# Merge tiles of the pooling branch: five of them moved behind the last block's gates, on rotating PSUM pairs

## Time and profile before

| | before |
|---|---|
| time, median of 3 | 1339.87 us (1339.74 to 1340.09) |
| profiled execution, slowest core | span 1355.5 us (cores 1346.2 to 1355.5) |
| TensorE matmul busy | 1194.9 us, 88% |
| VectorE busy | 1038.3 us, 77% |
| ScalarE busy | 655.7 us, 48% |
| chain that ended last | PE 58%, issue 16%, ACT 10%, DVE 10%, DMA 5% |
| 446 to 480 us (one block) | PE 29.8, DVE 31.1, ACT 31.1 us busy, granted clock 1.00 |
| 510 to 544 us (last block) | PE 24.6, DVE 26.9, ACT 27.2 us busy, clock 0.85 |
| 567 to 606 us (second merge) | PE 35.7, DVE 15.7, ACT 7.2 us busy, clock 0.94, DMA share 0.99 |

### The profile page before, as it was taken

One profiled execution on the slowest core, in us unless ns is written; L12 is line 12 of the kernel. 1 busy time (PEld: TensorE's weight loads), 2 busy tenths in 40 slices (PEclk: granted clock), 3 DMA queues, 4 the chain that ended last, 5 costly groups with the idle time before them and its releaser, 6 DMA issues.

```text
span 1355.5 us, 17233 instructions; the slowest of 8 cores (1346.2 to 1355.5 us)
## 1 busy us (share of the span) xinstructions
PE 1194.9 (88%) x5458; PEld 546.8 (40%) x5538; DVE 1038.3 (77%) x817; ACT 655.7 (48%) x821; POOL 231.4 (17%) x370
## 2 busy tenths in 40 slices
PE   7789999899888886899997886788878999999997
PEld 1543344344333332334443443344423444444443
DVE  0579799548999988734554999999999999999322
ACT  1662233589899998213564575322344444453100
POOL 0141222000000000201112322222111233322000
PEclk9798888899999998899998997999989999999999
DMA  9937324254444342893433446667366677765322
GB/s 292 311 78 167 88 56 117 51 147 121 119 128 118 94 110 70 161 219 101 141 140 83 116 97 126 106 127 147 66 109 121 107 128 122 123 113 87 93 94 93
DMA packets 68551, 165.72 MB, mean 122 GB/s; under 512 B 13792, under 2 KB 15216, under 8 KB 66416
## 3 DMA queue, kind: packets, MB, share of 16 engines
q0 software_dynamic: 32576, 67.65, 32.3%
q1 hardware_dynamic: 28976, 95.40, 20.7%
q10 hardware_dynamic: 6912, 1.58, 0.6%
HBM read 166.42 MB, written 34.35 MB: 148 GB/s over the span
## 4 chain that ended last, share of the span: by engine, by line
PE 58%; issue 16%; ACT 10%; DVE 10%; DMA 5%; ACTq 0%; SPq 0%; DVEq 0%; POOL 0%; another core or an unknown queue 0%; POOLq 0%
PE psum L454 15%; PE psum L777 11%; PE psum L754 6%; PE psum L769 6%; DVE arena L1412 5%; PE psum L490 3%; DMA arena<-t1S 3%; PE psum L736 3%; PE psum L628 2%; PE psum L608 2%; PE psum L726 2%; ACT arena L1099 2%; PE psum L597 2%; PE psum L617 2%; PE psum L465 1%
## 5 line engine op out<-in xcount | busy, mean ns | idle before, releaser
L1412 DVE SCALAR_TENSOR_TENSOR arena<-arena 128x1024 f32<-128x1024 f32 x358 | 437.8, 1279 | 25.0 <-ACT arena L1133 12.7
L454 PE MATMUL psum<-arena 128*128 128x512 bf16 x1001 | 255.1, 409 | 9.2 <-ACT arena L1013 7.3
L769 PE MATMUL psum<-arena 128*128 128x512 bf16 x768 | 179.2, 388 | 38.9 <-DVE arena L1425 38.9
L754 PE MATMUL psum<-arena 128*128 128x512 bf16 x768 | 180.3, 389 | 11.2 <-ACT arena L1113 11.1
L777 PE MATMUL psum<-arena 128*128 128x512 bf16 x745 | 164.7, 379 | 2.9 <-DVE arena L1435 1.7
L454 PEld LDWEIGHTS psum<-arena 128*128 128x128 bf16 x1024 | 104.9, 104 | 145.1 <-issue 85.3
L1110 ACT ACTIVATE arena<-psum 128x1024 f32<-128x1024 f32 x48 | 49.3, 1027 | 176.8 <-DVE arena L1412 97.5
L769 PEld LDWEIGHTS psum<-arena 128*128 128x128 bf16 x768 | 74.7, 99 | 131.4 <-issue 50.2
L754 PEld LDWEIGHTS psum<-arena 128*128 128x128 bf16 x768 | 76.2, 101 | 105.9 <-issue 23.6
L777 PEld LDWEIGHTS psum<-arena 128*128 128x128 bf16 x768 | 75.1, 98 | 92.4 <-issue 2.0
L990 ACT ACTIVATE arena<-psum,arena 128x1024 f32<-128x1024 f32 (+1 forms) x96 | 78.4, 917 | 6.5 <-DVE arena L1303 4.1
(11 more groups left out here) (131 smaller groups left out, 1618.5 us busy)
## 6 DMA issues: line engine op xcount, KB each, us to landing
arena<-wup POOLq DMA_DIRECT2D x96, 256.0 KB, 6.2
arena<-xtok SPq DMA_DIRECT2D x32, 512.0 KB, 17.3
arena<-arena POOLq DMA_DIRECT2D x26, 512.0 KB, 5.5
arena<-wmod SPq DMA_DIRECT2D x24, 512.0 KB, 12.3
arena<-win POOLq DMA_DIRECT2D x40, 256.0 KB, 6.1
gelS<-arena SPq DMA_DIRECT2D x8, 1024.0 KB, 9.1
arena<-wmodt SPq DMA_DIRECT2D x16, 512.0 KB, 5.1
arena<-gelS SPq DMA_DIRECT2D x8, 1024.0 KB, 5.0
```

The source lines that it names most:

```text
L454: i = e.matmul(out, wt[:, k * 128:(k + 1) * 128], src[:, k, :], start=k == 0, stop=k == 7)
L754: m = e.matmul(rows(out, 128), wgb[u % 3][:, k * 128:(k + 1) * 128], hf4[:, t0 + 4 * p:t0 + 4 * p + 4, k, :], start=k == 0, stop=k == 7)
L769: m = e.matmul(rows(out, 128), wub[u % 3][:, k * 128:(k + 1) * 128], hf4[:, t0 + 4 * p:t0 + 4 * p + 4, k, :], start=k == 0, stop=k == 7)
L1412: e.scalar_tensor_tensor(out=rows(sums_of(u), 64), in0=gp3s[u % 3][:, dy:dy + 16, dx:dx + 64], scalar=V("ffn_conv_w", t * 24 + j), in1=row ...
```

```diff
--- before.py
+++ after.py
@@ -320,6 +320,15 @@
             return [v[:, 0:hw, 0:64]] + ([v[:, hw + 32:, 0:64]] if hw > 1 else [])
 
 
+        gone = [(3, 2), (4, 2), (5, 2), (7, 2), (7, 3)]
+        at_slot = [(n, t) for n in N8 for t in R4 if (n, t) not in gone]
+        t1_keys = [(n, t) for n in N8 for t in R4]
+        TILE = dict(zip(at_slot, t1_keys))
+        LAST = t1_keys[len(at_slot):]
+
+        def pair_1(n, t):
+            return 2 * ((LAST.index((n, t)) + 3) % 4) if (n, t) in LAST else 6
+
         win_at = [("u", 0), ("u", 1), ("zg", 0), ("zg", 1), ("u", 2), ("zg", 2), ("zg", 3), ("u", 3),
                   ("u", 4), ("zg", 4), ("u", 5), ("zg", 5), ("u", 6), ("zg", 7), ("u", 7), ("zg", 6)]
         win_keys = [(k, BO[i]) for k, i in win_at]
@@ -341,7 +350,6 @@
         d_gelS = [count("d_gelS%d" % i, BO[i::2], 16) for i in R2]
         s_cond = count("s_cond", range(24, 40))
         d_gel = count("d_gel", N8, 16)
-        t1_keys = [(n, t) for n in N8 for t in R4]
         d_t1S = [count("d_t1S%d" % i, [k for k in t1_keys if k[1] % 2 == i], 16) for i in R2]
         tl_keys = [(t, oc) for oc in N8 for t in R2] + [(t, oc) for t in (2, 3) for oc in N8]
         at_l = {k: i for i, k in enumerate(tl_keys)}
@@ -620,10 +628,10 @@
             def merge1g(n, t):
                 if t == 0:
                     e.wait_ge(*d_c1w[n % 2][n, 1])
-                proj(("c1g", n, t), s_sig1[n, t], 7, wring[2 * (n % 2) + 1], hx[:, t])
+                proj(("c1g", n, t), s_sig1[n, t], pair_1(n, t) + 1, wring[2 * (n % 2) + 1], hx[:, t])
 
             def merge1p(n, t):
-                out = open_bank(("c1p", n, t), s_t1[n, t], 6)
+                out = open_bank(("c1p", n, t), s_t1[n, t], pair_1(n, t))
                 for k in N8:
                     m = e.matmul(out, wring[2 * (n % 2)][:, k * 128:(k + 1) * 128], ypool3[:, k, 512 * t:512 * t + 512], start=k == 0, stop=k == 7)
                 m.then_inc(pe_done, 1)
@@ -670,26 +678,28 @@
                     e.wait_ge(*d_lruw[n % 2][n])
                     e.wait_ge(*s_xcb[n])
                     gates(n, 0, 0)
-                    merge1g(n - 1, 3)
-                    merge1p(n - 1, 3)
-                    merge1g(n, 0)
+                    merge1g(*TILE[n - 1, 3])
+                    merge1p(*TILE[n - 1, 3])
+                    merge1g(*TILE[n, 0])
                     gates(n, 0, 1)
-                    merge1p(n, 0)
+                    merge1p(*TILE[n, 0])
                     gates(n, 1, 0)
-                    merge1g(n, 1)
+                    merge1g(*TILE[n, 1])
                     gates(n, 1, 1)
-                    merge1p(n, 1)
+                    merge1p(*TILE[n, 1])
                 if n == 7:
                     e.wait_ge(*s_der["GG1"])
                     turn_gain(0, GG1, 6)
                 if 0 < n < 7:
                     conv(n + 1)
-                merge1g(n, 2)
-                merge1p(n, 2)
+                if (n, 2) in TILE:
+                    merge1g(*TILE[n, 2])
+                    merge1p(*TILE[n, 2])
                 if n < 6:
                     zu(n + 2)
-            merge1g(7, 3)
-            merge1p(7, 3)
+            for n, t in LAST:
+                merge1g(n, t)
+                merge1p(n, t)
 
 
             def merge2_open(j):
@@ -1032,27 +1042,29 @@
             sig1(0, 1)
             for n in N8:
                 if n:
-                    sig1(n - 1, 3)
+                    sig1(*TILE[n - 1, 3])
                     gate_in(n, 0, 0)
                     gate_in(n, 0, 1)
-                    sig1(n, 0)
+                    sig1(*TILE[n, 0])
                     decay(n, 0)
                     gate_in(n, 1, 0)
                     gate_in(n, 1, 1)
-                    sig1(n, 1)
+                    sig1(*TILE[n, 1])
                     if n == 7:
                         gain_in(0, 6)
                     squared(n, 0)
                     decay(n, 1)
                     squared(n, 1)
-                sig1(n, 2)
+                if (n, 2) in TILE:
+                    sig1(*TILE[n, 2])
                 if n < 7:
                     conved(n + 1)
                 rooted(n, 0)
                 rooted(n, 1)
                 if n < 6:
                     padded(n + 2)
-            sig1(7, 3)
+            for n, t in LAST:
+                sig1(n, t)
 
             def sig2(j):
                 t, oc = tl_keys[j]
@@ -1296,16 +1308,22 @@
                     e.wait_ge(*d_t1S[t % 2][(n, t - 2) if t > 1 else (n - 1, t + 2)])
                 e.wait_ge(*s_sig1[n, t])
                 e.wait_ge(pe_done, full["c1p", n, t])
-                e.scalar_tensor_tensor(out=t1w[t % 2], in0=sgA, scalar=1.0, in1=ps[6], op0=ALU.add, op1=ALU.mult).then_inc(*s_t1.tick((n, t)))
+                e.scalar_tensor_tensor(out=t1w[t % 2], in0=sgA, scalar=1.0, in1=ps[bank["c1p", n, t]], op0=ALU.add, op1=ALU.mult).then_inc(*s_t1.tick((n, t)))
+
+            def slot_sums(n, t):
+                if (n, t) in TILE:
+                    sums(*TILE[n, t])
 
             def scan0(n):
                 e.wait_ge(*s_b[n, 1, 0])
                 e.tensor_tensor_scan(out=m2[0], data0=ra[0], data1=ib[0], initial=0.0, op0=ALU.mult, op1=ALU.add).then_inc(*s_scan.tick((n, 0)))
 
-            def scan1(n):
+            def scan1a(n):
                 e.wait_ge(*s_b[n, 1, 1])
                 e.tensor_tensor_scan(out=m2[1][:, 0:CT][:, ::-1], data0=ra[1][:, 0:CT][:, ::-1], data1=ib[1][:, 0:CT][:, ::-1],
                                      initial=0.0, op0=ALU.mult, op1=ALU.add).then_inc(*s_scan.tick((n, 1)))
+
+            def scan1b(n):
                 e.wait_ge(*s_scan[n, 1])
                 e.tensor_tensor_scan(out=m2[1][:, CT:TT][:, ::-1], data0=ra[1][:, CT:TT][:, ::-1], data1=ib[1][:, CT:TT][:, ::-1],
                                      initial=m2[1][:, 0:1], op0=ALU.mult, op1=ALU.add).then_inc(*s_scan.tick((n, 2)))
@@ -1335,16 +1353,16 @@
             for j in range(2, 5):
                 modulate(0, j)
             for n in N8:
-                sums(n, 0)
+                slot_sums(n, 0)
                 if n:
                     both(n - 1)
                     pregate(n, 0)
-                sums(n, 1)
+                slot_sums(n, 1)
                 if n:
                     gated(n - 1)
                     pregate(n, 1)
                     modulate(n, 0)
-                sums(n, 2)
+                slot_sums(n, 2)
                 if n == 6:
                     e.wait_ge(*s_cond.last)
                     e.wait_ge(*s_modA[5])
@@ -1364,10 +1382,19 @@
                     modulate(n, 2)
                 scaled_in(n, 0)
                 scan0(n)
+                if n == 7:
+                    sums(*LAST[0])
                 scaled_in(n, 1)
-                sums(n, 3)
-                scan1(n)
+                slot_sums(n, 3)
+                if n == 7:
+                    sums(*LAST[1])
+                scan1a(n)
+                if n == 7:
+                    sums(*LAST[2])
+                scan1b(n)
+            sums(*LAST[3])
             both(7)
+            sums(*LAST[4])
             gated(7)
 
             def sums2(j):
@@ -1781,8 +1808,11 @@
                         for i in COND[n]:
                             if i + 2 < 40:
                                 load_wm2(i + 2)
-                    store_t1(n, t)
+                    if (n, t) in TILE:
+                        store_t1(*TILE[n, t])
                 if n == 7:
+                    for key in LAST:
+                        store_t1(*key)
                     e.wait_ge(*s_gt[0])
                     e.dma_start(out=ggS[0].rearrange("(c p) -> c p", p=128), in_=gt[0:8]).then_inc(*d_ggS.tick(0))
 
```

## The result

The changed kernel takes 1358.39 us in the median of four runs (1354.36 to 1360.5) against 1339.8 us. The ratio of the times is 1.0115, with a 95% interval of 1.0071 to 1.0158: about 15 us slower. The plain medians lie 18.6 us apart. In two of the four executions (1360.1 and 1360.5 us) cores 6 and 7 had a mean granted clock of 0.94 instead of about 0.96; the other two lie 14.6 and 16.9 us above the kernel before.

The account below looks back on a forecast made before the run. The prediction took the loop through ScalarE, not TensorE, to set a recurrent block's 34.3 us. Its terms were -2 + 6.6 + 4 = +8.6 us, rounded down for absorption to 1348 us, range 1339 to 1356.

Parts of the forecast that it names:

- the give-back in the second merge: Next stage's 3.10 us wait for VectorE gives back part of 5 to 7 us on TensorE, leaving 4 net.
- TensorE's slots didn't set the block's length: Recurrent blocks: TensorE already waits 1.41 us for ScalarE ahead of the next projection; ScalarE's loop sets the 34.3 us.
- ScalarE's saving of 0.5 us a slot: Blocks 3, 4, 5, 7: each slot left out saves about 0.5 us of ScalarE, 2 us in all.
- The low clock behind the idle: Blocks 3 to 5: TensorE's wait grows to about 4.4 us, slowing the projection; 2.2 us a block, 6.6 in all.
- The last block: Five sums between VectorE's last scans: output about 2 us later; fourth gate projection waits for a bank, 5 to 7 us on TensorE.

## Why the direction was right and one term of the sum had the wrong sign

The kernel became slower by 1.15% (interval 0.71% to 1.58%), about 15 us, from 1339.8 us. The prediction was 1348 us, +8.6 in its sum, with a range up to 1356 us. It was right in direction and about half of the size, because one step, the give-back in the second merge, had the wrong sign; the ratio puts the time at 1355.2 us, just inside the range, and the plain median of the four executions, 1358.4 us, is above it. The main causes are two: a low TensorE clock that the emptied slots bring on (5 to 6 us, counted with what the slots save; 6.7 us by itself) and a second merge whose weights and stored tiles are loaded late (4 to 7 us). The other 4.5 to 5.1 us come from the sums and the opening around the last block's scans.

**TensorE's slots didn't set the block's length.** The prediction read this from a wait of 1.41 us for ScalarE ahead of the projection, with the tiles running just before it. Right: with the slots empty, TensorE waited 3.0 to 4.8 us instead, and none of the blocks got the 3.45 us back that were taken out. Only block 3 became shorter, by 0.4 to 0.5 us, on four of the eight cores. Taking work from an engine that already waits makes its wait longer.

**ScalarE's saving of 0.5 us a slot.** Borne out in size, and seen once the clock was kept up: with unused matmuls in the three empty slots the four block periods from the third to the seventh scan sum to 135.7 us, 1.4 less than before, about three times 0.5. Those slots also lost a sum on VectorE, and no run separates the two.

**The low clock behind the idle, priced at 2.2 us a block.** Right. The projection that follows the idle took 9.0 to 10.9 us instead of 7.94, in the three slots of all eight cores. The granted clock over such a stretch was 0.74, and the periods of blocks 4 to 6 grew from 34.3 to 35.5, 36.2 and 36.2 us in the median core. The four periods from block 3 on grew by 5.3 us in all, where the prediction had 6.6 less 1.5 for these three slots. Filling the slots with matmuls whose results nothing reads brought the projection back to 7.94 us and the four periods from 142.4 to 135.7 us, with the tiles still in their new order. That rules out the new order as the cause. The whole times point the same way, from a ratio of 1.0115 to 1.0057, but their intervals overlap. The delay shows in the block behind the empty slot: ScalarE waits 2.40 us for the late projection, which holds back the next block's gates and its first tile, on whose sigmoid ScalarE waits again. The Trainium skill, "TensorE: Matmul & The Clock Gate", section "What's actually happening", says that the array falls to 1.2 GHz when idle and that activity releases it; by that rule, this case's trace agrees, with 0.74 granted behind 4.41 us of idle and 7.94 us again behind 0.92 us.

**The last block.** The prediction put the last recurrent output 2 us later, for four more sums of 0.68 us among VectorE's last scans, and 5 to 7 us on TensorE because the fourth gate projection of the second merge would wait for the last sigmoid's bank and pull the products of the merge's opening behind it. The traces agree. Counted from the seventh scan's end, the output came 1.9 us later on core 2. The fourth projection waited 1.70 us, 7.07 us of products followed it, and VectorE, with the recurrent output ready, waited 4.09 us for them; before, TensorE had waited 6.01 us for that output. Block 7 and the opening together grew by 4.5 us on the slowest core of before and 5.1 us in the median core, at or just under the low end of the forecast. This is read from the traces alone: the kernel that was to have that projection behind the other three tiles' products gave no measurement. An estimate from the rows is that it would end the opening 1.7 us earlier, 8.5 us behind the last scan instead of 10.2, where it was 6.9 before; what makes up the rest is open.

**The step that failed: the give-back in the second merge.** The prediction said that a later start would in part fill a wait of 3.10 us for VectorE, itself held by loads, and took 1 to 3 us off for it (5 to 7 us became 4); it named the weight loads that start later, but gave them no price of their own. The traces have the opposite sign: the rest of the merge, behind its opening, grew from 47.5 to 54.6 us in the median core and from 51.7 to 55.8 on the slowest of before. Two loads hang on the tiles that were moved. Ten weight loads of 256 KB wait until the last tile has been multiplied, since they overwrite what it reads; that product had been done 14 us ahead of the last scan's end and is now done 5.5 us ahead of it. Part of this delay is the choice of bank, which the prediction did not look at: the fifth of the moved tiles takes the bank of the first, and its product waited 2.49 us for the first one's sum. The reloads of the stored tiles stand behind the last store on SyncE's queue, and that store waits for a sum that now comes behind the last scan. The DMA engines thus have nearly nothing to do in the 10 us up to the end of that product (a share of 0.08, where the same stretch had 0.58 before), and the traffic falls into the merge, where their share was already 0.99. The output weights then landed 37.0 us after their issue instead of 22.5, and VectorE waited 28.3 us for reloaded tiles instead of 22.2. In the kernel before, delaying only the weight loads (8.8 us, against 8.5 us in the changed kernel) cost the merge 4.0 us in the median core, delaying only the reloads (6.4 us, against 8.5 us) 1.2 us, and both 7.6 us, which covers the whole difference. Each of these figures is from one execution. In the changed kernel, issuing two reloads ahead of the last two stores left 52.7 us; but the kernel with unused matmuls, where nothing was done to the reloads, had 52.8 us, so this gain is not shown.

So the sum as measured on the slowest core of before is +5.8 us (blocks), +4.5 (last block and opening), +4.1 (second merge) and 1.0 in stretches that the change doesn't touch: 15.5 us but for rounding. That the forecast missed by no more is in part luck: in the traces the slowest core of before already had a long second merge, and the median core lost 18.9 us.

## What to carry to other kernels

Before work is moved out of a stage, read what its engine does just ahead of the step on the loop: if it waits there already, the work was free, and here it also kept the clock up. Then list everything that waits for the moved work by its name, the loads and stores on other queues above all. The loads that started 8.5 us later here cost nothing in their own stage and were paid for in the next one, where the DMA engines were full.

## What the runs showed of the hardware

TensorE had a third granted clock, 0.81, beside full and half. In the 140 us from 100 to 240 us core 2 had 0.82 in the profile of before and 0.98 in that after, 139.0 against 130.5 us busy, and it reached the recurrent blocks 17.7 us later (270.1 against 252.4 us). In one execution of the kernel with unused matmuls, cores 4 and 5 (0.98 from 100 to 240 us) began the blocks at 250.6 and 252.8 us and the other six (0.82) at 269.4 to 271.6; a row of sixteen 512-column f32 matmuls took 7.03 us on core 4 and 8.56 us on core 0.
